# Two of six token tiles through an expert layer as dense products with gate matrices, four by gathered rows

## The diff under test

The first layer's expert stage is a new function. Four tiles (0, 1, 2, 5) are gathered, in 512 steps. For the other two (3, 4) nothing is gathered. Their chosen indices and gates are transposed, made into one-hot matrices on VectorE (64 batches of 4 tokens), multiplied on TensorE into a gate matrix of 128 x 128 experts for each token, and stored in DRAM (16.8 MB). From step 286 to 498, 128 blocks of 128 experts are worked: both tables come in whole (0.5 MB of u, 0.5 MB of v a block, and 0.5 MB of gates for every 4 blocks), TensorE makes the dot products of 256 tokens with 128 experts, ScalarE the Gelu, VectorE multiplies by the gates, TensorE adds up the sums in four PSUM banks. For this the ring has 7 places instead of 8, and 4 from step 147 on, and from step 286 the gathered rows are weighted and added on VectorE (`add`) instead of TensorE. The routing of each later tile runs in 33 steps one after the other, at steps 52, 104, 150, 198 and 300. Nothing of the second layer's projection is formed ahead; that stage now runs with the job order of the first layer, with its first two chunks of weights loaded beforehand. The second layer's expert stage keeps its code, with two places for the slots instead of three.

```diff
-def projection_order(l):
-    norms = {0: {(1, 0): (2,), (2, 0): (3,), (3, 0): (4,), (4, 0): (5,)}, 1: {(0, 5): (AHEAD_TILES,)}}[l]
+def scan_order():
+    return [(n, i) for n, tiles in ((0, (0, 1)), (1, (0, 1)), (2, (0, 1)), (3, (0, 1)), (4, (0, 1, 2, 3)), (3, (2, 3)), (2, (2, 3)), (1, (2, 3)),
+                                    (0, (2, 3, 4, 5)), (1, (4, 5)), (2, (4, 5)), (3, (4, 5)), (4, (4, 5))) for i in tiles]
+def projection_order():
+    norms = {(1, 0): (2,), (2, 0): (3,), (3, 0): (4,), (4, 0): (5,)}
     jobs, loads, places, resident = [], [], [], [None, None]
-    if l == 0:
-        jobs += [("norm", i, h) for i in range(2) for h in range(2)]
-    wanted = [("scan", i, n) for n, i in scan_order(l)] + [("attn", i, n) for n in range(len(ATTN_CHUNKS)) for i in range(TILES)]
+    jobs += [("norm", i, h) for i in range(2) for h in range(2)]
...
-                    if going_on and p == NT - 2:
-                        sp.wait_ge(q_s_ready, routed)
-                        ahead_load(0)
-                        for kind in range(2):
-                            for a in range(2):
...
-                def ahead_product(n, kt):
-                    j, c = AHEAD_PRODUCTS[n]
-                    lo, hi = read_columns(l + 1, j, *SCAN_CHUNKS[c])
-                    if kt == 0:
-                        pe.wait_ge(ahead_w[c % 2], 16 * (c // 2 + 1))
-                        pe.wait_ge(ahead_kept, 2 * j + 2)
-                        if n >= 2:
-                            pe.wait_ge(ahead_out, n - 1)
-                    mm = pe.matmul(ps[:, 2 + n % 2, lo:hi], uT[:, kt, j * P:(j + 1) * P], win[c % 2][:, kt, lo:hi], start=(kt == 0), stop=(kt == KT - 1))
-                    if kt == KT - 1:
-                        mm.then_inc(ahead_done, 1)
...
+GATHERED = [0, 1, 2, 5]
+DENSE = [3, 4]
+ROUTED = {1: 1, 2: 3, 3: 4, 4: 2, 5: 5}
+ROUTE_FROM = {1: 52, 2: 104, 3: 150, 4: 198, 5: 300}
+RING_EARLY, RING_LATE = 7, 4
+NARROW_AT = 21 * RING_EARLY
+DENSE_FROM, DENSE_TO = 286, 498
+GROUP = 32
+GROUPS = 2 * P // GROUP
+BATCH = 4
+BATCHES = 2 * P // BATCH
+FORM_AT = [152 + 3 * f // 2 for f in range(BATCHES // 2)] + [203 + 12 * f // 5 for f in range(BATCHES // 2)]
+BLOCKS_A_LOAD = 4
+PICKS_AT = (ROUTE_FROM[2] + 3 + ROUTE_STEPS, FORM_AT[BATCHES // 2] - 4)
...
+def route_at(step):
+    found = []
+    for m, w in ROUTE_FROM.items():
+        at = step - w
+        found += [(m, what) for what, place in (("norm_first", -12), ("root", -11), ("norm_last", -10), ("turn", -8), ("turned0", -7), ("turned1", -6),
+                                                ("exps", 29)) if at == place]
+        found += [(m, "query", at + 5)] if 0 <= at + 5 < 16 else []
+        found += [(m, "keep_query", (at + 1) // 4)] if at in (-1, 3, 7, 11) else []
+        found += [(m, "scores", (at - 1) // 4)] if at in (1, 5, 9, 13) else []
+        found += [(m, "keep_scores", (at - 2) // 4)] if at in (2, 6, 10, 14) else []
+        found += [(m, "step", at - 3)] if 3 <= at < 3 + ROUTE_STEPS else []
+    return found
...
+        staging = shared[:, 0:PK * GROUP].rearrange("p (i t) -> p i t", t=GROUP)
+        picks = shared[:, PK * GROUP:PK * GROUP + 4 * BATCH * PK].rearrange("p (w u t i) -> p w u t i", w=2, u=2, t=BATCH)
+        du = [shared[:, n * D:(n + 1) * D].rearrange("p (k e) -> p k e", k=KT) for n in range(2)]
+        dv = [shared[:, (2 + n) * D:(3 + n) * D] for n in range(2)]
+        dg = [shared[:, (4 + n) * D:(5 + n) * D].rearrange("p (a i t) -> p a i t", a=GROUPS, t=GROUP) for n in range(2)]
+        pairT, small = sb("pairT", [P, KT, 2 * P]), sb("small", [P, 4 * PK])
+        indT, cols = small[:, 0:3 * PK].rearrange("p (a t) -> p a t", a=3), small[:, 3 * PK:4 * PK]
+        act_out = [small[:, n * 2 * P:(n + 1) * 2 * P] for n in range(2)]
+        by_group = lambda x: x.rearrange("p (a t) -> p a t", t=GROUP)
...
+                    if before[n] is not None:
+                        if before[n] < DENSE_FROM:
+                            pool.wait_ge(pe_used, before[n] + 1)
+                        else:
+                            pool.wait_ge(summed, before[n] - DENSE_FROM + 1)
+                    gather_row(pool, t["peer_uv"], ring_row(n), slot[p % 2][:, k:k + 1]).then_inc(row_in[place_of[n]], 16)
+                pool.wait_ge(summed, N - DENSE_FROM)
...
+                def store_gates(n):
+                    sp.wait_ge(evicted, GROUP // BATCH * (n + 1))
+                    sp.dma_start(s["gate"][n], staging.rearrange("p i t -> p (i t)")).then_inc(gates_out, 16)
+                def load_u(k):
+                    sp.dma_start(du[k % 2].rearrange("p k e -> p (k e)"), t["dense_u"][k]).then_inc(u_in[k % 2], 16)
+                def load_v(k):
+                    sp.dma_start(dv[k % 2], t["dense_v"][k]).then_inc(v_in[k % 2], 16)
+                def load_gates(n):
+                    sp.dma_start(dg[n % 2].rearrange("p a i t -> p a (i t)"), s["gate"].rearrange("a p n -> p a n")[:, :, n * BLOCKS_A_LOAD * GROUP:(n + 1) * BLOCKS_A_LOAD * GROUP]).then_inc(g_in[n % 2], 16)
+                def next_block(k):
+                    sp.wait_ge(block_dots, k + 1)
+                    if k + 2 < PK:
+                        load_u(k + 2)
+                    sp.wait_ge(block_sums, k)
+                    if k and k + 1 < PK:
+                        load_v(k + 1)
+                    if k and k % BLOCKS_A_LOAD == 0 and k // BLOCKS_A_LOAD + 1 < PK // BLOCKS_A_LOAD:
+                        load_gates(k // BLOCKS_A_LOAD + 1)
...
+                    if step == FORM_AT[-1] + 4:
+                        sp.wait_ge(gates_out, 16 * GROUPS)
+                        sp.wait_ge(formed, BATCHES)
+                        load_u(0)
+                        load_gates(0)
+                        load_v(0)
+                        load_u(1)
+                        load_v(1)
+                        load_gates(1)
...
+                def form(f):
+                    pe.wait_ge(picked, f + 1)
+                    if f >= 2:
+                        pe.wait_ge(evicted, f - 1)
+                    for n in range(BATCH):
+                        mm = pe.matmul(ps[:, 2 + f % 2, n * PK:(n + 1) * PK], picks[:, 0, f % 2, n], picks[:, 1, f % 2, n], start=True, stop=True)
+                    mm.then_inc(formed, 1)
+                def dots(k):
+                    pe.wait_ge(u_in[k % 2], 16 * (k // 2 + 1))
+                    if k < 2:
+                        pe.wait_ge(evicted, BATCHES)
+                    else:
+                        pe.wait_ge(act_done, k - 1)
+                    for kt in range(KT):
+                        mm = pe.matmul(ps[:, 2 + k % 2, 0:2 * P], du[k % 2][:, kt, :], pairT[:, kt, :], start=(kt == 0), stop=(kt == KT - 1))
+                    mm.then_inc(block_dots, 1)
+                def sums(k):
+                    pe.wait_ge(mult_done, k + 1)
+                    pe.wait_ge(v_in[k % 2], 16 * (k // 2 + 1))
+                    if k == 0:
+                        pe.wait_ge(banks_free, 2)
+                    for d in range(2):
+                        for c in range(2):
+                            mm = pe.matmul(ps[:, 4 + 2 * d + c, :], act_out[k % 2][:, d * P:(d + 1) * P], dv[k % 2][:, c * 512:(c + 1) * 512], start=(k == 0), stop=(k == PK - 1))
+                    mm.then_inc(block_sums, 1)
...
+                    if step == DENSE_FROM - 1:
+                        dots(0)
+                    if step in blocks_at:
+                        k = blocks_at[step]
+                        if k + 1 < PK:
+                            dots(k + 1)
+                        sums(k)
...
+                def evict(f):
+                    act.wait_ge(formed, f + 1)
+                    if f % (GROUP // BATCH) == 0 and f:
+                        act.wait_ge(gates_out, 16 * (f // (GROUP // BATCH)))
+                    at = f % (GROUP // BATCH) * BATCH
+                    act.activation(staging[:, :, at:at + BATCH].rearrange("p i t -> p t i"), ps[:, 2 + f % 2].rearrange("p (t i) -> p t i", t=BATCH), ACT.Copy).then_inc(evicted, 1)
+                def activate(k):
+                    act.wait_ge(block_dots, k + 1)
+                    if k >= 2:
+                        act.wait_ge(block_sums, k - 1)
+                    act.activation(act_out[k % 2], ps[:, 2 + k % 2, 0:2 * P], ACT.Gelu).then_inc(act_done, 1)
...
+                def add(n):
+                    p, k = n // SLOTS, n % SLOTS
+                    acc = free if p == 2 else y
+                    v.wait_ge(w_ready, n + 1)
+                    row, by = ring_row(n)[:, D:2 * D], wts[:, k:k + 1]
+                    if k == 0:
+                        v.tensor_scalar(acc, row, by, None, ALU.mult).then_inc(summed, 1)
+                    else:
+                        if n > DENSE_FROM:
+                            v.wait_ge(summed, n - DENSE_FROM)
+                        v.scalar_tensor_tensor(acc, row, by, acc, ALU.mult, ALU.add).then_inc(summed, 1)
...
+                def pick(f):
```

(89 more changed lines are left out.)

426 lines of the change are left out of this document (365 added, 61 removed).

## The program it belongs to

```python
def _peer(h, w_q, keys, u_tab, v_tab):
    ...
    def block(tb):                       # 128 tokens
        q = (tb @ w_q).astype(F32).reshape(PEER_BLOCK, PEER_HEADS, 2, PEER_HALF)
        s = jnp.einsum('thpd,hpnd->thpn', q, keys)
        top_s, top_i = lax.top_k(s, PEER_TOPK)
        ...
        best_s, pos = lax.top_k(cand_s, PEER_TOPK)
        idx = jnp.take_along_axis(cand_i, pos, axis=-1)
        gate = jax.nn.softmax(best_s, -1)
        u = jnp.take(u_tab, idx, axis=0).astype(F32)
        act = jax.nn.gelu(jnp.einsum('td,thkd->thk', tb.astype(F32), u), approximate=False)
        v = jnp.take(v_tab, idx, axis=0).astype(F32)
        return jnp.einsum('thk,thkd->td', gate * act, v)
```

## Baseline

| what | before |
|---|---|
| median of runs, us | 5403.07 |
| profiled execution, us (its span) | 5392.33 (5390.5) |
| mean granted TensorE clock | 0.824 |
| busy: TensorE, VectorE, ScalarE, GpSimd | 73%, 67%, 34%, 34% |
| gathers (queue q0): bytes, share of 16 engines | 1387.51 MB, 63.4% |
| first expert stage: its first matmul starts, us | 1127.87 |
| second projection stage: its first matmul starts, us | 3144.7 |

### One profiled run, no edit

One profiled execution on the slowest core, in us unless ns is written; L12 is line 12 of the kernel. 1 busy time (PEld: TensorE's weight loads), 2 busy tenths in 40 slices (PEclk: granted clock), 3 DMA queues, 4 the chain that ended last, 5 costly groups with the idle time before them and its releaser, 6 DMA issues. The chain is left out here.

```text
span 5390.5 us, 87650 instructions
## 1 busy us (share of the span) xinstructions
PE 3960.7 (73%) x32934; PEld 1909.0 (35%) x32934; DVE 3602.6 (67%) x7849; ACT 1848.0 (34%) x5439; POOL 1846.5 (34%) x1903
## 2 busy tenths in 40 slices
PE   7997978877676676767677669787886767676666
PEld 3454568533131121312211125466853313122110
DVE  1685567678768677676774457666767876767645
ACT  2333322133343333333343323342223333333333
POOL 0240033034444444444343313203304444444432
PEclk8997889989687787867788989888998869677666
DMA  7776444479999999999999977504338999999998
GB/s 264 234 233 241 161 127 135 149 291 407 421 421 421 421 419 418 417 421 416 395 417 419 421 268 234 169 19 139 112 127 357 401 421 421 421 420 419 420 421 352
DMA packets 422842, 1723.54 MB, mean 320 GB/s; under 512 B 98344, under 2 KB 204376, under 8 KB 254808
## 3 DMA queue, kind: packets, MB, share of 16 engines
q0 software_dynamic: 200832, 1387.51, 63.4%
q1 hardware_dynamic: 200136, 303.02, 16.2%
q10 hardware_dynamic: 21456, 27.40, 1.5%
HBM read 1628.56 MB, written 92.94 MB: 319 GB/s over the span
## 5 line engine op out<-in xcount | busy, mean ns | idle before, releaser
L2763 PE MATMUL pe_ps<-pe_ring,lent 64*64 64x512 f32 x8960 | 1588.4, 797 | 877.5 <-ACT lent L2853 873.7
L2933 DVE SCALAR_TENSOR_TENSOR pe_ring<-pe_ring,ro_tb 128x1024 f32<-128x1024 f32 x1120 | 1369.8, 1226 | 799.9 <-DMA pe_ring<-in_peer_uv,ro_slot 770.2
L2310 POOL DMA_INDIRECT pe_ring<-in_peer_uv,ro_slot x1120 | 1253.8, 1119 | 1615.2 <-PE pe_ps L2763 1549.9
L2763 PEld LDWEIGHTS pe_ps<-pe_ring,lent 64*64 64x64 f32 x8960 | 289.1, 159 | 1986.9 <-ACT lent L2853 1929.5
L2847 ACT ACTIVATE pe_wts<-pe_raw 128x1 f32<-128x1 f32 x1280 | 259.0, 202 | 1875.0 <-DVE pe_ring L2933 1618.3
L2853 ACT ACTIVATE lent<-c_eye,pe_wts 128x64 f32<-128x64 f32 x1280 | 445.1, 348 | 42.0
L2849 ACT ACTIVATE pe_wts<-pe_wts,ro_gates 128x1 f32<-128x1 f32 x1280 | 376.5, 294 | 41.6
L2763 PE MATMUL pe_ps<-first_place,lent 64*64 64x512 f32 x1280 | 233.7, 810 | 191.9 <-ACT lent L2853 186.6
L2310 POOL DMA_INDIRECT first_place<-in_peer_uv,ro_slot x160 | 187.6, 1173 | 536.0 <-POOLq L127 300.0
L1595 POOL TENSOR_TENSOR ch_m<-ch_at,ch_joins 128x256 f32<-128x256 f32 x288 | 207.8, 759 | 328.7 <-DVE ch_at L1882 315.7
L1061 PE MATMUL pp_ps<-pp_opening 128*128 128x439 f32 (+2 forms) x864 | 309.3, 516 | 10.7 <-issue 9.4
(11 more groups left out here) (424 smaller groups left out, 5692.2 us busy)
## 6 DMA issues: line engine op xcount, KB each, us to landing
at_aw<-in_w_ada SPq DMA_DIRECT2D x10, 4096.0 KB, 13.6
pe_ring<-in_peer_uv,ro_slot POOLq DMA_INDIRECT x1120
peer_wq<-in_peer_wq SPq DMA_DIRECT2D x16, 1024.0 KB, 7.6
pp_opening<-in_w_in SPq DMA_DIRECT2D x9, 1756.0 KB
peer_wq<-in_w_in SPq DMA_DIRECT2D x9, 1756.0 KB, 8.6
lent<-gdt_dram SPq DMA_DIRECT2D x22, 640.0 KB
gdt_dram<-pp_turn_gout POOLq DMA_DIRECT2D x40, 320.0 KB, 8.7
rwt_dram<-pp_turn_out POOLq DMA_DIRECT2D x48, 256.0 KB, 5.0
```

Source lines behind the costliest of these rows:

```text
L2310: return pool.indirect_dma_start(dst, None, table, bass.IndirectOffsetOnAxis(ap=index, axis=0))
L2763: mm = pe.matmul(ps[to, y_bank(p) + c, :], diag[rows, n % DIAGS, :], ring_row(n)[rows, D + c * 512:D + (c + 1) * 512], start=(k == 0), sto ...
L2933: v.scalar_tensor_tensor(row, row, 1.0, tb[p % 2][:], ALU.mult, ALU.mult, accum_out=raw[p % 2][:, k:k + 1]).then_inc(dots_done, 1)
```

## A guess before measuring

The DMA engines were taken to bound the first expert stage: 875 us to step 286, then 925, 60 and 25, make 1,885 us, 132 less. Less 55 for the projection, net 77 us faster: 5325 us, range 5200 to 5440.

## Timing with the edit

The edit cost 2.7% of the run time.

The changed kernel takes 5540.15 us (median of 10 runs, 5507.52 to 5579.62) against 5394.31 us before on the same chips. The ratio is 1.0272 with a 95% interval of 1.0237 to 1.0307: slower by 2.7%, where 77 us faster was forecast. The profiled execution took 5507.77 us (span 5506.0), 115 us more than the profiled one of before.

The account below looks back on a forecast made before the run.

Parts of the forecast that it names:

- The stage before is bound by the DMA engines: First expert stage before: DMA share 1.01 at 420 GB/s, 768 gathers taking 1,920 of roughly 2,017 us.
- By bytes the stage gains 240 us: First expert stage: 640 us of gathers removed, about 400 us of tables and gate matrices added; about 240 us gained.
- 30 more for weights no longer loaded in it: First expert stage: the next layer's weights are no longer loaded there, some 30 us gained.
- Packed routing and picks cost 130 us before step 286: Four windows before step 286: ring hides only part, 130 us lost; with 715 for gathers and 30 for start, 875 us.
- The length of a packed step: Routing packed in 33 steps: 3.4 us a step instead of 2.5; 4 us and more in two windows with picks.
- 925 us by bytes: From step 286: 226 gathers, 565 us, and 360 us of tables and gates make 925 us.
- 60 more for the ring and small packets: From step 286: four ring places and small gate packets add 60 us.
- 25 for the last norms: End of the first expert stage: three norms add 25 us.
- VectorE needs only 2.7 us of a step from 286 on: From step 286: VectorE needs 2.7 us of a 4.2 us step, except in the fifth routing window.
- The projection of the second layer costs 55 us more: Second layer's projection: goes back from 290 us towards the first layer's 355 us; 55 us charged.
- The slower branch: From step 150: short ring, lockstep and dependent VectorE work keep DMA at 80%; 200 us more, about 5510; slower 0.21.
- the two failed terms: First expert stage: 875 us up to step 286, and 925 us plus 60 and 25 us after it.

## Afterwards

### Why the prediction was wrong

The main cause of the slowdown is that work is packed onto VectorE in bursts which the ring of buffers bridges only in part, so the DMA engines idle in the gathered steps before the dense blocks: the first 286 steps took 745 us before and 988 us after, while the DMA share fell from 1.00 to 0.93 and 0.85. A step is one gather (128 row pairs, 1 MB) with its dot product; the first expert stage has 768 steps before and 512 after. A packed window is the routing of a tile in 33 steps on end; picks are the one-hot matrices of the gate matrices. Three runs give prices. With the routing alone packed in the kernel of before, the ring of 8 left as it was, the kernel went from 5396.54 to 5557.56 us, with 21 us for a window in most tiles and 92 us for the first layer's stage. With the forming of the gate matrices left out of the changed kernel, steps 147 to 286 took 456 us instead of 540. With 7 places instead of 4 besides, they took 425.

What the prediction said, in short, and what came:

- The stage before is bound by the DMA engines: right. Their share was 1.00 to 1.01 at 411 to 421 GB/s.
- By bytes the stage gains 240 us, and 30 more for weights no longer loaded in it: the bytes were right. The stage moved 835 MB before and 722 after; the 113 MB between them are 268 us at 421 GB/s. The gain is only worth its time where the DMA engines are kept busy. It was never collected: the stage takes 2083 us (1127 to 3210), 66 more than before.
- Packed routing and picks cost 130 us before step 286, which is then reached after 875 us: this is the first step of the prediction that failed, and the larger one. The 745 us for the gathers and the start were right to the microsecond; the term of 130 us measured 243, and step 286 was reached after 988 us. The length of a packed step was well read (3.4 us was said, 3.4 to 3.5 measured without picks, 3.9 in the window into which the norm of a later tile falls; 4 and more was said, 4.2 to 4.4 measured with them), but what lies around it was not:
  - The ring was credited with too much: with all 8 places a packed window 30 us too long still cost 21.
  - The picks take 1.6 us a batch, not 1.4 (four 128x128 compares in 1.12 us), 64 times.
  - The ring of four was not priced before step 286; without any forming, four places instead of seven cost 31 us there.
  - The waits that are not for gathers were left out: in steps 147 to 286 VectorE stood 11 us for the first gates, before them 6 us for the token rows of a later tile, and over all 286 steps 21 us for scores.

  The parts that runs separate are 84 us for forming and 31 us for the ring. The other 128 us (58 in steps 0 to 147, 70 in 147 to 286 with neither forming nor the ring of four) hold four packed windows; at the 21 us measured with 8 places these make 84. The last 44 us are not separated: waits such as those above can be a part (without forming and with 7 places one of 9 us for the first block was left), and the windows lie closer together than in the run with packing alone and have 7 places, so the ring has less to fill in between.
- From step 286 on, 925 us by bytes, 60 more for the ring and small packets, 25 for the last norms: this is the second step that failed; 1010 us were said, 1095 measured. The 212 steps with blocks took 1016 us, at 369 GB/s in the mean, not 421.
  - In steps 286 to 336, with the fifth window and the first 30 blocks, TensorE was busy 252 of 263 us, and with half of the dot products of a block left out they took 245. The sum had no term for TensorE.
  - From step 336 on the DMA share was 0.98, but the rate 381 GB/s. Reading the gates in pieces of 4 KB instead of 512 bytes gave 27 us back and 396 GB/s, so the small packets (or their places, which that run changed too) are one part; what else lowers the rate is open. With half the dot products left out this stretch went from 754 to 747 us, with half the tables not loaded to 694 us: the transfers bound it, and TensorE at 6.9 us a block (about 670 us) is a second bound just under it. A part of the ring is not excluded.
  - From step 498 to the next projection there are 78 us: the last 14 steps run at 3.5 us with the dense tiles' norms among them on VectorE, and the last tile's norm and store follow with 33 us.
- VectorE needs only 2.7 us of a step from 286 on, except in the fifth routing window: that held. It was busy 432 of 754 us from step 336 on (2.7 us a step), and steps 300 to 336, with the routing, took 5.2 us each instead of 4.7.
- The projection of the second layer costs 55 us more: right, 57 us (290 to 347).
- The slower branch, 5510 us if the short ring, the lockstep of blocks and gathers, and dependent VectorE work keep the DMA engines at 80% from step 150 on, was nearest to the outcome. Its place and size are not the measured ones: 58 us were lost before step 147, with 7 places; the share was 0.85 in steps 147 to 286 and 0.89 up to 336; after that it was 0.98, at a lower rate. That 5510 comes near the measured time is in part luck.

How the sum of the profiled runs closes: before step 286 +243 us, the rest of the stage 1095 us against the 1274 that the last 482 gathers took before, -179 us, the projection +57 us. That is +121 us; the spans differ by 115.5, so some 5 us came back elsewhere. Against the forecast the two failed terms are 113 and 85 us; with the first alone put right the kernel would have been no faster than before.

The Trainium skill, VectorE: DVE Perf Modes, "The TRN2 errata", gives (N+151)/0.96 ns for a float32 addition of two tensors, 691 ns for 512 elements and 2291 for 2,048. The trace agrees within 1% for its own float32 operations on two tensors: 684 and 2286 ns. The Trainium skill, DMA: Bandwidth & Descriptors, "Specifications", has 512 bytes as the least transfer for full rate. Here, beside gathers and table loads, 512-byte pieces were slower than 4 KB ones from another place of the same tensor, 381 against 396 GB/s over the same steps; the measurement decides for this mix.

### What to carry to other kernels

When transfers bound a loop, work added to another engine is free only as long as each stretch of the loop, not the mean over a tile, stays under the time of a transfer; a ring of 8 places hid 9 of the 30 us of a burst of 33 steps. Before trading bytes for work, add up the busiest engine for the densest ten steps and compare that with the transfer of one step. And when the bytes of a stretch are cut, look for the next bound: here TensorE stood 11% below the transfers, so a cut to half of the table bytes was worth 57 us and not 130.

### What the runs showed of the hardware

- Float32 products of 128x128 weights leave two records each on TensorE: the 8 products of 256 columns of a block have 16 records and take 3.62 us, the 4 of 512 columns have 8 and take 3.60 us, at full granted clock. Taking the time of one record for that of a product would halve the price. These are the products of neighbouring blocks, back to back:

```profile
3106.54 3.62 PE L3156 MATMUL bl_ps<-bl_pairT,bl_ring 128*128 128x256 f32 x16
3109.99 3.60 PE L3167 MATMUL bl_ps<-bl_ring,bl_small 128*128 128x512 f32 x8
3113.42 3.62 PE L3156 MATMUL bl_ps<-bl_pairT,bl_ring 128*128 128x256 f32 x16
```

- The granted clock, a mean over the stretch of the levels 1.2 and 2.4 GHz (0.5 and 1), was 0.97 in steps 286 to 498, where TensorE worked block after block, and 0.73 to 0.76 in the gathered steps before, where it waited between short products. Its busy share does not tell the clock: it was 67% to 71% in steps 147 to 286 of the changed kernel, of the one without forming, and of the one before, and the clock 0.76, 0.65 and 0.82.
- A DMA share of 0.98 does not fix the rate: 381 GB/s with a gather queue, tables in 4 KB lines and gates in 512-byte pieces, 396 with the gates in 4 KB pieces (share 0.99), 421 with the gathers alone (share 1.01).
